# Two of the four weight-quarter sums of the FFN input made by accumulating DMAs from GpSimd, and the seven products in another order

## The edit

In the 40 Strassen chunks the quarters are loaded in another order. GpSimd issues two DMAs for each chunk that add a quarter from HBM onto one that lies in a stage slot (`accum_op=ALU.add`): d onto c, once c has landed, and c onto a, once a has been converted. VectorE makes the two sums that remain (`make_acd`, `make_abcd`). The signs of the activations' sums change with it (`sum_halves_signed`, and a negative scale in `f_product`). The products come in the order of `strassen_added`, with Q3 second in place of Q2.

```diff
+def added_units(half_sums, width=UW):
+    u, q = len(UNIT_AT), len(FREED)
+    UNIT_AT.extend((q + 1, q, q + 2, q + 2, q + 1, q + 3, q + 3))
+    UNIT_SUMS.extend((0, 0, 0, 2 * half_sums + 1, 0, 0, 2 * half_sums + 2))
+    UNIT_W.extend((width,) * SU)
+    FREED.extend((u + 2, u + 5, u + 7, u + 7))
...
+            def add_quarter(c, u, i, done):
+                q = UNIT_AT[u]
+                nc.gpsimd.dma_start(stage[:, SLOT[q], :], w_ffn_in[4 * c + i], accum_op=ALU.add).then_inc(done, 16)
+
+            def sum_cd(c):
+                u = U_FS + SU * (c - PLAIN_FFN) + 1
+                q = UNIT_AT[u]
+                pool.wait_ge(landed[SLOT[q]], LANDS[q])
+                add_quarter(c, u, 2, cd_added)
+
+            def add_quarters():
+                sum_cd(PLAIN_FFN)
+                for c in range(PLAIN_FFN, FT):
+                    u = U_FS + SU * (c - PLAIN_FFN)
+                    pool.wait_ge(lo_ready, u + 1)
+                    add_quarter(c, u + 4, 0, quarters_added)
+                    pool.wait_ge(lo_ready, u + 2)
+                    if c + 1 < FT:
+                        sum_cd(c + 1)
...
+                elif U_FS <= u < U_X and i == 1:
+                    act.wait_ge(cd_added, 16 * (c + 1))
+                elif U_FS <= u < U_X and i == 4:
+                    act.wait_ge(quarters_added, 16 * (c + 1))
...
                 hi(u + 5)
-                keep_product(u + 2, cs, 0)
                 hi(u + 6)
+                keep_product(u + 3, cs, 0)
...
+            def make_acd(c):
+                u = U_FS + SU * (c - PLAIN_FFN)
+                first, third = stage[:, SLOT[UNIT_AT[u]], :], stage[:, SLOT[UNIT_AT[u + 2]], :]
+                dve.wait_ge(lo_ready, u + 3)
+                dve.wait_ge(quarters_added, 16 * (c - PLAIN_FFN + 1))
+                V.tensor_tensor(third, third, first, ALU.add).then_inc(sums_made, 1)
+
+            def make_abcd(c):
+                u = U_FS + SU * (c - PLAIN_FFN)
+                third, fourth = stage[:, SLOT[UNIT_AT[u + 2]], :], stage[:, SLOT[UNIT_AT[u + 5]], :]
+                dve.wait_ge(lo_ready, u + 6)
+                dve.wait_ge(sums_made, UNIT_SUMS[u + 3])
+                V.tensor_tensor(fourth, fourth, third, ALU.add).then_inc(sums_made, 1)
...
             def ffn_chunk(c):
                 u, cs = U_FS + SU * (c - PLAIN_FFN), CS_F + c - PLAIN_FFN
-                following = (u + SU, cs + 1)
                 lo(u + 4)
                 lo(u + 5)
-                make_s4(u, cs)
+                make_abcd(c)
...
                 lo(u + 6)
-                make_s3(*following)
+                if c + 1 == FT:
+                    make_s3(U_X, CS_F + 20)
                 lo(u + 7)
...
                 lo(u + 8)
-                make_s2(*following)
-                make_s1(*following)
+                if c + 1 == FT:
+                    make_s2(U_X, CS_F + 20)
+                    make_s1(U_X, CS_F + 20)
                 lo(u + 9)
+                if c + 1 < FT:
+                    make_acd(c + 1)
                 if c % 2 == 0:
                     f_sum_321(c // 2 - 1)
                 c12_c11(u, cs)
...
+            def strassen_added(s, u, cs, units, chunks, turn):
+
+                pe.wait_ge(lo_ready, at(u + 1, units, turn))
+                pe.wait_ge(copied, at(3 * cs, 3 * chunks, turn))
+                product(u, Q1, lambda i: s[:, 1, 0, i], True)
+                pe.wait_ge(lo_ready, at(u + 2, units, turn))
+                pe.wait_ge(c_read, at(3 * cs, 3 * chunks, turn))
+                product(u + 1, Q3, lambda i: tset[:, 2, i], True)
+                pe.wait_ge(lo_ready, at(u + 3, units, turn))
+                product(u + 2, Q2, lambda i: tset[:, 3, i], True)
+                pe.wait_ge(lo_ready, at(u + 4, units, turn))
+                pe.wait_ge(copied, at(3 * cs + 1, 3 * chunks, turn))
+                product(u + 3, Q1, lambda i: tset[:, 1, i], False)
+                pe.wait_ge(lo_ready, at(u + 5, units, turn))
+                pe.wait_ge(copied, at(3 * cs + 2, 3 * chunks, turn))
+                product(u + 4, Q1, lambda i: tset[:, 0, i], False)
+                pe.wait_ge(lo_ready, at(u + 6, units, turn))
+                product(u + 5, Q4, lambda i: s[:, 1, 1, i], True)
+                pe.wait_ge(lo_ready, at(u + 7, units, turn))
+                pe.wait_ge(c_read, at(3 * cs + 1, 3 * chunks, turn))
+                product(u + 6, Q3, lambda i: s[:, 0, 1, i], False)
...
 STRASSEN_ORDER = [0, 2, 3, 1]
+ADDED_ORDER = [2, 0, 3, 1]
```

More of the change, by code:

```diff
@@ L136 @@
 for c in range(FT - PLAIN_FFN):
-    strassen_units(CS_F + c)
+    added_units(2 * CS_F + c)
 assert len(UNIT_AT) == U_X and len(FREED) == Q_X
 for n in range(NX - 1):
-    strassen_units(CS_X + n, PIECES[n % 3] * P)
-strassen_units(CS_X + NX - 1, PIECES[-1] * P, (0, 1, 2, 4, 5, 3, 6))
+    strassen_units(CS_F + 20 + n, PIECES[n % 3] * P)
+strassen_units(CS_F + 20 + NX - 1, PIECES[-1] * P, (0, 1, 2, 4, 5, 3, 6))
 assert len(UNIT_AT) == U_END
@@ L220, in block_program @@
         irms = sb("irms", [P, 4, NB], F32)
-        fscale = sb("fscale", [P, 2], F32)
+        fscale = sb("fscale", [P, 3], F32)
         mean2 = sb("mean2", [P, NB], F32)
@@ L332, in block_program @@
         hi_ready, lo_ready, sums_made, unit_done = sem("hi_ready"), sem("lo_ready"), sem("sums_made"), sem("unit_done")
+        cd_added, quarters_added = sem("cd_added"), sem("quarters_added")
         copied, c_read, sig_ready, sig_used = sem("copied"), sem("c_read"), sem("sig_ready"), sem("sig_used")
@@ L457, in _ @@
             load_x(1, 0)
-            sp.wait_ge(unit_done, DONE[last + 1])
+            sp.wait_ge(unit_done, DONE[last + 2])
             bring_sums(0, 3)
-            sp.wait_ge(unit_done, DONE[last + 2])
+            sp.wait_ge(unit_done, DONE[last + 3])
             bring_sums(0, 1)
             spill_sums(FP - 2)
-            sp.wait_ge(unit_done, DONE[last + 3])
             bring_sums(0, 2)
@@ L591, in _ @@
                         pool.wait_ge(x2sq_used, b + 1)
+                    add_quarters()
                 if phase == 0:
@@ L618, in hi @@
                 q = UNIT_AT[u]
+                c, i = (u - U_FS) // SU, (u - U_FS) % SU
                 if UNIT_SUMS[u]:
                     act.wait_ge(sums_made, UNIT_SUMS[u])
+                elif U_FS <= u < U_X and i == 1:
+                    act.wait_ge(cd_added, 16 * (c + 1))
+                elif U_FS <= u < U_X and i == 4:
+                    act.wait_ge(quarters_added, 16 * (c + 1))
                 else:
@@ L1163, in c12_c11, with sum_halves_signed @@
                                 copies[:, 0:2, :], ALU.add).then_inc(c_read, 1)
+            def make_acd(c):
[10 more added lines that the diff above has]
+                V.tensor_tensor(fourth, fourth, third, ALU.add).then_inc(sums_made, 1)
+            def sum_halves_signed(t):
+                V.tensor_tensor(t[:, 2, :], t[:, 2, :], t[:, 0, :], ALU.subtract).then_inc(dve_step, 1)
+                dve.wait_ge(dve_step, step.up())
+                V.tensor_tensor(t[:, 0, :], t[:, 1, :], t[:, 0, :], ALU.subtract).then_inc(dve_step, 1)
+                dve.wait_ge(dve_step, step.up())
+                V.scalar_tensor_tensor(out=t[:, 1, :], in0=t[:, 2, :], scalar=-1.0, in1=t[:, 1, :],
+                                       op0=ALU.mult, op1=ALU.subtract).then_inc(dve_step, 1)
+                dve.wait_ge(dve_step, step.up())
+                V.scalar_tensor_tensor(out=t[:, 3, :], in0=t[:, 1, :], scalar=-1.0, in1=t[:, 3, :],
+                                       op0=ALU.mult, op1=ALU.subtract).then_inc(t_made, 1)
             def sum_halves(t):
@@ L1722, in f_product @@
                 V.scalar_tensor_tensor(out=f_pair[c // 2 % 2][:, at_:at_ + 2, :], in0=up.rearrange("p (h s) -> p h s", h=2),
-                                       scalar=fscale[:, 1:2], in1=cb[:, 0, :].rearrange("p (h s) -> p h s", h=2),
+                                       scalar=fscale[:, 1:2] if c < PLAIN_FFN else fscale[:, 2:3], in1=cb[:, 0, :].rearrange("p (h s) -> p h s", h=2),
                                        op0=ALU.mult, op1=ALU.mult).then_inc(f_ready, 1)
@@ L1756, in x_sums @@
                 dve.wait_ge(v_made, 2 * i + 2)
-                sum_halves(t_ffn[:, i % 2])
+                sum_halves_signed(t_ffn[:, i % 2])
             def x_low(i):
@@ L1780, in _ @@
             V.tensor_scalar(fscale[:, 1:2], fscale[:, 0:1], S * UNSCALE, None, ALU.mult).then_inc(fscale_ready, 1)
+            V.tensor_scalar(fscale[:, 2:3], fscale[:, 0:1], -S * UNSCALE, None, ALU.mult).then_inc(fscale_ready, 1)
             V.tensor_scalar(mean2[:, :], rms[:, 2, :], fscale[:, 0:1], None, ALU.mult).then_inc(dve_step, 1)
@@ L1785, in _ @@
             dve.wait_ge(rinv_copied, 1)
-            dve.wait_ge(fscale_ready, 1)
+            dve.wait_ge(fscale_ready, 2)
             evict_ffn(0)
@@ L1811, in _ @@
             x_low(7)
-            make_s3(U_FS, CS_F)
             lo(u + 8)
             lo(u + 9)
```

(11 more changed lines are left out.)

## What the kernel has to compute

```python
D_MODEL, SEQ = 2048, 512
D_FF = -(-8 * D_MODEL // (3 * 256)) * 256        # 5632
...
x = x + RMSNorm(mix)
x = x + RMSNorm(SwiGLU(RMSNorm(x)))              # float32
```

## The kernel as it stood

| | before |
|---|---|
| median of 2 runs | 2452.33 us |
| span of the profiled execution | 2450.2 us |
| TensorE busy | 2430.8 us (99%) |
| VectorE busy | 2127.4 us (87%) |
| ScalarE busy | 1174.6 us (48%) |
| GpSimd busy | 118.5 us (5%) |
| DMA, mean over the span | 130 GB/s |
| granted TensorE clock | 9 tenths or more in all 40 slices |

### Profiler output for the unedited kernel

One profiled execution on the slowest core, in us unless ns is written; L12 is line 12 of the kernel. 1 busy time (PEld: TensorE's weight loads), 2 busy tenths in 40 slices (PEclk: granted clock), 3 DMA queues, 4 the chain that ended last, 5 costly groups with the idle time before them and its releaser, 6 DMA issues.

```text
span 2450.2 us, 45714 instructions
## 1 busy us (share of the span) xinstructions
PE 2430.8 (99%) x19390; PEld 1897.1 (77%) x19390; DVE 2127.4 (87%) x2296; ACT 1174.6 (48%) x1408; POOL 118.5 (5%) x93
## 2 busy tenths in 40 slices
PE   9999999999999999999999999999999999999998
PEld 4444445888888888858648888888888888888887
DVE  7998788788888888798898999999999998777776
ACT  5235334444444444456564555555555554444443
POOL 1000020000000000012310000000000000000011
PEclk9999999999999999999999999999999999999999
DMA  6221223233323323343343333333333346433436
GB/s 260 103 104 69 96 79 104 100 119 114 117 104 116 120 99 122 116 168 138 106 145 112 128 126 132 130 125 131 131 126 129 132 156 252 142 119 121 132 117 250
DMA packets 97208, 317.91 MB, mean 130 GB/s; under 512 B 9504, under 2 KB 26272, under 8 KB 95648
## 3 DMA queue, kind: packets, MB, share of 16 engines
q1 hardware_dynamic: 97056, 315.81, 37.4%
HBM read 292.18 MB, written 23.59 MB: 129 GB/s over the span
## 4 chain that ended last, share of the span: by engine, by line
PE 82%; DVE 13%; issue 3%; ACT 1%; DMA 1%; POOL 0%; DVEq 0%; SPq 0%; ACTq 0%; POOLq 0%
PE psum L1985 16%; PE psum L1987 16%; PE psum L1986 16%; PE psum L1978 5%; PE psum L1979 5%; PE psum L1980 5%; PE psum L2323 5%; PE psum L2324 5%; PE psum L2325 5%; DVE region_f L1359 3%; DVE wq L1119 2%; ACT wq L631 1%; DVE region_f L1678 1%; DVE region_t L1126 1%; DVE stage L1142 0%
## 5 line engine op out<-in xcount | busy, mean ns | idle before, releaser
L1119 DVE SCALAR_TENSOR_TENSOR wq<-stage,wq 128x1024 f16<-128x1024 f32 (+1 forms) x758 | 902.4, 1200 | 232.2 <-ACT wq L631 227.5
L631 ACT ACTIVATE wq<-stage 128x1024 f16<-128x1024 f32 (+1 forms) x758 | 776.6, 1030 | 678.3 <-DVE stage L1142 276.9
L1987 PE MATMUL psum<-region_t,wq 128*128 128x256 f16 x2368 | 645.5, 273 | 0.0
L1986 PE MATMUL psum<-region_t,wq 128*128 128x256 f16 x2368 | 645.5, 273 | 0.0
L1985 PE MATMUL psum<-region_t,wq 128*128 128x256 f16 x2368 | 645.5, 273 | 0.0
L1985 PE MATMUL psum<-region_f,wq 128*128 128x256 f16 x1776 | 484.1, 273 | 1.7 <-DVE work L1157 1.5
L1987 PE MATMUL psum<-region_f,wq 128*128 128x256 f16 x1776 | 484.1, 273 | 0.0
L1986 PE MATMUL psum<-region_f,wq 128*128 128x256 f16 x1776 | 484.1, 273 | 0.0
L1978 PE MATMUL psum<-region_f,wq 128*128 128x512 f16 x720 | 273.4, 380 | 1.2 <-DVE wq L1119 1.2
L1980 PE MATMUL psum<-region_f,wq 128*128 128x512 f16 x720 | 273.2, 379 | 0.0
L1979 PE MATMUL psum<-region_f,wq 128*128 128x512 f16 x720 | 273.2, 379 | 0.0
(11 more groups left out here) (265 smaller groups left out, 3011.3 us busy)
## 6 DMA issues: line engine op xcount, KB each, us to landing
stage<-w_ffn_in_chunks SPq DMA_DIRECT2D x176, 512.0 KB, 3.9
stage<-w_gate_chunks SPq DMA_DIRECT2D x128, 512.0 KB, 3.8
stage<-w_ffn_out_chunks SPq DMA_DIRECT2D x64, 448.0 KB, 3.7
stage<-w_in_chunks SPq DMA_DIRECT2D x52, 512.0 KB, 5.6
stage<-w_o_chunks SPq DMA_DIRECT2D x32, 512.0 KB, 4.3
stage<-w_ffn_out_chunks SPq DMA_DIRECT2D x32, 512.0 KB, 3.9
stage<-w_branch_chunks SPq DMA_DIRECT2D x24, 512.0 KB, 3.4
t_spill<-region_f SPq DMA_DIRECT2D x22, 512.0 KB, 3.2
```

Source lines behind the costliest of these rows:

```text
L631: nc.scalar.activation(dst, stage[:, SLOT[q], 0:UNIT_W[u]], ACT.Copy, scale=WSCALE).then_inc(hi_ready, 1)
L1119: V.scalar_tensor_tensor(out=slot[:, 1, 0:w], in0=stage[:, SLOT[q], 0:w], scalar=WSCALE, in1=slot[:, 0, 0:w], op0=ALU.mult, op1=ALU.subtra ...
L1986: mm(to, w[:, 0, w_at:w_at + P], x[:, 1, :], start=False, stop=False, skip_group_check=True)
L1987: return mm(to, w[:, 1, w_at:w_at + P], x[:, 0, :], start=False, stop=stop, skip_group_check=True)
```

## Forecast, written ahead of the run

TensorE was taken to bound the kernel where the change acts, busy 18.31 of 18.31 us in two chunks. A new wait of 1.2 us in 40 chunks gave 2452 + 48 = 2500 us, range 2453 to 2575 us.

## Measured

New time over old: 1.0281, so slower.

| | before | after |
|---|---|---|
| median of 2 runs | 2452.33 us | 2521.06 us (2520.53 to 2521.58) |
| span of the profiled execution | 2450.2 us | 2518.7 us |
| TensorE busy | 2430.8 us (99%) | 2444.7 us (97%) |
| VectorE busy | 2127.4 us (87%) | 2039.4 us (81%) |
| GpSimd busy | 118.5 us (5%) | 187.6 us (7%) |

The kernel became 68.7 us slower: ratio 1.0281, 95% interval 1.0251 to 1.0311. VectorE does 88 us less, as meant. In the traces the Strassen chunks of the FFN input begin at 1291.5 us before and 1291.2 us after, and the FFN output begins at 2025.1 us before and 2093.4 us after. The stage grew from 733.6 to 802.2 us, by 68.6 us, so the whole loss lies in it.

A forecast was written before the change was run, and what follows sets the result against it.

The forecast's parts named there:

- No gain from VectorE's relief: In the FFN input chunks, taking two sums of 1.23 us off VectorE gains nothing directly: no TensorE wait to remove.
- The late read: VectorE's last bank read ends about 4 us into a chunk, against 2.62 us: 1.2 us wait each, 48 us.
- an accumulation of 8 us or more: In the same chunks, an accumulating DMA this slow would cost 3 us a chunk, some 2570 us.
- The strongest way to the other side: Accumulating DMA as quick as the plain load, VectorE's freed sums pull the read forward, TensorE never waits: 2452 us.

## Looking back

### Why the prediction was right, and which term it missed

**Main cause.** TensorE was busy for every microsecond of the stage before (the 40 Strassen chunks of the FFN input: 1376 matmuls in 150 us, no wait in the trace), so work taken off VectorE could not help; the change made TensorE wait in these chunks 39 times for one thing and 40 times for another. First, VectorE's last read of a chunk's banks Q3 and Q4 is queued behind a sum that waits for the accumulating DMA, while the new order of products needs that read before the second product and not the fourth: 33.3 us of idle time. Second, the fourth and fifth products now follow each other in bank Q1, with a ScalarE copy between them: 19.0 us of idle time. A matmul's record lasts 0.27 us but the next matmul starts 0.11 us after it, so each gap costs 0.16 us more than the idle time shown: 39.5 us for the read and 25.4 us for the copy. With the read moved ahead of that sum the kernel took 2480.13 us; with the copy also made early (so that the partial sum kept lacks a product), 2454.15 us, against 2451.51 us before and 2521.06 us for the change.

**No gain from VectorE's relief: right.** The prediction said there was no TensorE wait for it to remove. VectorE's busy time fell by 88 us, and with both new waits taken away the time was still 0.1% above before.

**The late read: right in mechanism, nearly right in size.** It forecast that the accumulating DMA lands 1 to 2 us into the new chunk, that the banks come free at about 4 us, and a wait of 1.2 us a chunk, 48 us. Its own terms add up to a little more: 1.5 us for the landing, 1.23 us for the sum, 0.55 us for half of two further sums and 0.69 us for the read are 3.97 us, which less the first product's 2.62 us is 1.35 us a chunk, 54 us. In one chunk of the trace after, the chunk began near 1612.0 us, the DMA landed 1.0 us into it and the read was done 3.0 us into it; in the next chunk, which has the two further sums, the read was done at 3.8 us. The wait came to 39.5 / 40 = 1.0 us a chunk. The DMA that the sum waits for was put at 5 to 6 us and took 5.5 us (median of 38), so the DMA was sized rightly; it was issued 4.5 us before that chunk began, where 4 us was assumed.

**The step that failed: the sum had one term too few.** The prediction counted only the wait for the read, and nothing of bank Q1. In the new order `product(u + 3, Q1)` is followed at once by `product(u + 4, Q1)`, and between them `keep_product(u + 3)` must copy the bank. The diff shows it: the second of the two waits for `copied` now stands right behind the product that is copied, where in the kernel before another product (Q3) stood between. The copy's record lasts 0.38 us, and TensorE is idle for 0.48 us and loses 0.16 us of overlap: 0.64 us a chunk. Left without its accumulating DMAs, the kernel showed the same 19.0 us of these waits. That term is the larger part of why the time was 2521 us and not 2500 us: 39.5 us in place of 48 us, and 25.4 us in place of nothing, with under 4 us not assigned.

**What was luck.** The 2500 us came as near as it did because one cost was put 8.5 us too high and another, of 25.4 us, was not seen. The range reached to 2575 us for an accumulation of 8 us or more, which did not come; 2521 us lies inside it for another reason. The chances were close to even (0.50 for slower by over 2%, 0.48 for within 2%), and 2500 us itself is 1.9% above before, where 2.8% was measured.

**The strongest way to the other side** was a quick DMA and a read pulled forward by VectorE's freed time, so that TensorE never waits and the time stays at 2452 us. The DMA was not quick (5.5 us against 3.9 us for a plain load before). Without any accumulating DMA the wait for the read was down to 4.8 us of idle time, so that half of it was nearly sound; but that kernel took 2485.82 us and not 2452 us, because of the copy.

**More DMA traffic as the cause: excluded.** With all 80 accumulating DMAs running and both waits away, TensorE made 1377 matmuls in 150 us, against 1376 before, and the stage took 734.7 us against 733.6 us.

### What to carry to other kernels

Where one engine is full, a change of order is priced by looking, for each bank or buffer, at how much time lies between its last reader and the next writer. Here the read of Q3 and Q4 was done at 1624.40 us before and wanted 5 us later; that slack became nothing. For Q1 the new order made a wait of 0.64 us in each chunk. An engine that works in order passes a wait on to everything queued behind it, so what the bottleneck needs soon goes ahead of what waits for a slow transfer; one moved line was worth 41 us here. Two products in the same bank with a copy between them cost 0.64 us each time here: 0.38 us for the copy, 0.10 us around it, and 0.16 us of lost overlap between matmuls. With another product between them, as before the change, the trace shows no wait.

### What the runs showed of the hardware that was not expected

An accumulating DMA from HBM into SBUF, issued by GpSimd, took the DMA engines twice as long per byte as the plain transfers issued by SyncE did. The page's DMA queues after (packets, MB, share of 16 engines), and the plain one before:

```profile
q1 hardware_dynamic: 97056, 315.81, 36.1%
q0 software_dynamic: 11520, 41.95, 9.6%
```
```profile
q1 hardware_dynamic: 97056, 315.81, 37.4%
```

That is 9.6 / 41.95 = 0.229% of the span per MB against 36.1 / 315.81 = 0.114%. The plain transfers took no longer than before (36.1% of 2518.7 us is 909 us, 37.4% of 2450.2 us is 916 us), so the doubling is not a slowdown that all transfers shared. An accumulating DMA issued while no other of its kind was under way landed in a median of 5.5 us, and one issued about 3.2 us behind another in 7.7 us, against 4.2 us for the loads beside them. The Trainium skill's page "Collectives: The Full Stack", section "The bandwidth ceiling: the fold count and why AG ≠ RS ≠ AR", says of the reduce step of a ring collective that its add needs two source reads, so that ReduceScatter runs at about half the rate of AllGather, which copies. The factor of 2.0 here is of the same size; that the reason is the same is not shown. No run here has a plain load issued by GpSimd, so what part of the doubled time, and of the 5.5 us, is the second read and what part is the issue from GpSimd (0.86 us of its own time for each) was not separated.
